# The end of a two-layer decoder kernel: the last residual add moved up, the final norm's scaling shared by VectorE, GpSimd and ScalarE

## The chip, the core and the metric

The kernel runs on one core of one Trainium2 chip. The metric is the device time of one execution in microseconds (us). The kernel before took 1159.1 us, the median of three executions (1158.9 to 1159.18). Inside a core the engines work side by side and wait for each other through semaphores: TensorE (PE) multiplies matrices into PSUM banks, VectorE (DVE) and ScalarE (ACT) work on rows of 128 partitions, GpSimd (POOL) does element-wise work between SBUF tiles, and SyncE (SP) issues the transfers between memory and SBUF.

## The reference, cut to what matters

The program is a decoder trunk of two layers for 512 tokens of width 1024, in float32. Each layer has an attention part and a squared-ReLU MLP, each added to the residual stream `x`. The last two steps are the ones that this change touches:

```python
        x = x + _mlp(_rmsnorm(x, norm_mlp[i]), w_mlp1[i], w_mlp2[i])
    return _rmsnorm(x, norm_final)

def _rmsnorm(x, g):
    xf = x.astype(jnp.float32)
    y = xf * lax.rsqrt(jnp.mean(xf * xf, axis=-1, keepdims=True) + EPS)
    return (y * g.astype(jnp.float32)).astype(x.dtype)
```

So each token's 1024 values are squared and summed, the sum gives one factor per token, and the output is value times factor times the norm weight of the column.

## The kernel before, in words

The residual stream lies in the tile `xT`. In the last MLP it is turned so that tokens lie on the partitions: `token_part(a, half)` (L605) is the part for token block `a` (128 tokens, a = 0 to 3) and column half 0 or 1 (512 columns). One output row block is therefore 128 partitions by 1024 columns, and half a block is 128x512. Below, "row 2" is token block 2, "1a" is its columns 0 to 511 and "1b" its columns 512 to 1023 for block 1, and so on.

The second matrix of the MLP is computed as seven products of quarter matrices, each in two PSUM banks (L899 to L919). VectorE adds each finished bank into `xT` (`product_added`, L2180, the add itself on L2196). Products 0 to 4 complete the column halves b of all four blocks, product 5 completes 0a and 1a, and product 6, the last, completes 2a (its first bank, `bank2`) and 3a (its second bank, `bank3`).

ScalarE then squares each completed half and sums it (`final_square`, L1519, the operation on L1523). When a block has both sums, a chain of small operations makes its factor: VectorE forms the mean and its reciprocal (`final_mean`, L2302 and L2303), ScalarE takes the square root (`root`, L1354), and VectorE refines it with three operations (`refined_root`, L2028 to L2030). Each of these waits for the one before. There are three such chains, called stages here: stage 0 for blocks 0 and 1 together, stage 1 for block 2, stage 2 for block 3. The factors lie in the small tile `fin`.

VectorE scales a finished block in one operation that multiplies by the factor and by the norm weight (`final_row`, L2308); the weight row `rstd_qk` comes by a transfer (L793). GpSimd and ScalarE share one half with it: GpSimd multiplies 3b by the weight (L2001), and ScalarE multiplies 3b by its factor (L1815, shown by the profile under the helper's line L1311). SyncE issues one store of 512 KB for each block, in the order 0, 1, 2, 3, each behind a wait for the block's scaling (L794 to L798), and then waits for all four.

The order on each engine is the order of the code: `last_group_end` (L2311) for VectorE, the last lines of the scalar and gpsimd blocks for the others. The program lets nothing overtake on an engine.

Of the kernel before, what the change touches and what calls it, by code (L numbers as in the profile page):

```python
# [28 lines left out]
ALU = mybir.AluOpType  # L29
# [3 lines left out]
P = 128  # L33
D = 1024
KT = D // P
S = 512
NQ = S // P
# [126 lines left out]
def trunk(nc, x, norm_mix_e, w_in_e, b_forget, sink_logits, w_out_e, norm_mix_o, w_in_o, norm_cq, norm_ckv,  # L164
          w_uq, w_ukv, w_out_o, norm_mlp, w_mlp1, w_mlp2, rel_bias, norm_final,
          c_onehot, c_fixed, c_rope, out):
    with ExitStack() as ctx:
        def sb(name, shape, dt=F32):
            return ctx.enter_context(nc.sbuf_tensor(name, shape, dt))

        def sem(name):
            return ctx.enter_context(nc.semaphore(name))
# [13 lines left out]
        xT = sb("xT", [P, KT, S])  # L186
# [32 lines left out]
        fin = sb("fin", [P, 4, NQ])  # L219
# [67 lines left out]
        otok = [praw[:, 0:1024], praw[:, 1024:2048], raw[:, 0, :], raw[:, 1, :]]  # L287
# [54 lines left out]
        final_squared = sem("final_squared")  # L342
        final_begun = sem("final_begun")
        gains_loaded_row = sem("gains_loaded_row")
        gain_taken = sem("gain_taken")
# [58 lines left out]
        fin_v = sem("fin_v")  # L404
        fin_a = sem("fin_a")
        fin_ready = sem("fin_ready")
# [95 lines left out]
        def pt_bank_of(j, i):  # L502

            banks = [b for _, b, _, _, _ in pt_parts(j)]
            return sum(1 for k in range(i) if banks[k + 1] != banks[k])
# [97 lines left out]
        gain_row = rstd_qk[:, :].rearrange("p (m c) -> p m c", m=KT)  # L603

        def token_part(a, half):  # L605

            return xT[:, 4 * half:4 * half + 4, P * a:P * (a + 1)]
# [5 lines left out]
        def squared_part(a, half):  # L613

            return (4 if half == 0 else 0) + a + 1
# [41 lines left out]
        def _(sp):  # L657
# [134 lines left out]
            sp.wait_ge(quarter_lo, HALVES * LAST_G + 13)  # L792
            sp.dma_start(rstd_qk[:, :], norm_final.rearrange("(o d) -> o d", o=1).to_broadcast([P, D])).then_inc(gains_loaded_row, 16)  # L793
            for a in range(NQ):  # L794
                sp.wait_ge(fin_v, a + 1)
                if a == NQ - 1:
                    sp.wait_ge(fin_a, 1)
                sp.dma_start(out[0, P * a:P * (a + 1), :], otok[a]).then_inc(out_stored, 16)  # L798
            sp.wait_ge(out_stored, 16 * NQ)

# [4 lines left out]
        def _(pe):  # L805
# [121 lines left out]
            def scores(j):  # L927
# [15 lines left out]
                if j == 2 * NH:  # L943
                    pe.wait_ge(dv_lo, 2)
                    pe.wait_ge(dk_taken, 1)
                    pe.wait_ge(kr_ready, 1)
                for i, (blk, b, col, width, _) in enumerate(units(j)):
                    if i == 0 or units(j)[i - 1][1] != b:
                        if j not in (0, 2 * NH):
# [359 lines left out]
        def _(act):  # L1309
            def copy(dst, src, scale=1.0):  # L1310
                return nc.scalar.activation(dst, src, ACT.Copy, scale=scale)  # L1311
# [23 lines left out]
            def f32(ap):  # L1335
                return ap.bitcast(F32)
# [15 lines left out]
            def root(norm, stage=0, cols=slice(0, NQ)):  # L1352
                act.wait_ge(rec_ready, NORMS.index(norm) + stage + 1)
                nc.scalar.activation(fin[:, 2, cols], fin[:, 1, cols], ACT.Sqrt).then_inc(root_ready, 1)  # L1354
# [164 lines left out]
            def final_square(a, half):  # L1519

                act.wait_ge(product_taken, BANKS_DONE * LAST_G + PARTS_TAKEN[(a // 2, half)] + a % 2 + 1)
                dump = square_dump[squared_part(a, half) - 1].rearrange("p (m c) -> p m c", m=4)
                nc.scalar.activation(dump, token_part(a, half), ACT.Square, accum_out=expsum[:, half, a:a + 1])\  # L1523
                    .then_inc(final_squared, 1)

            def mlp(layer, n0, norm):
                root(norm)
                for g in range(GROUPS):
                    fast_group(layer, n0, g)
# [196 lines left out]
            for c in range(2):  # L1726
                last = copy(bias_out[:, 512 * c:512 * (c + 1)], bank[1 + c][0:2 * NH, :])
# [20 lines left out]
            for r in range(32, P, 32):  # L1748
                last = copy(ki[1][r:r + 32, :], f32(ki[1][0:32, :]))
# [57 lines left out]
            final_square(1, 0)  # L1807
            root("final", 0, slice(0, 2))
            final_square(2, 0)
            root("final", 1, slice(2, 3))  # L1810
            final_square(3, 0)
            root("final", 2, slice(3, 4))
            act.wait_ge(fin_ready, 1)
            act.wait_ge(gain_taken, 1)
            copy(otok[3][:, 512:1024].rearrange("p (m c) -> p m c", m=4), token_part(3, 1), fin[:, 3, 3:4]).then_inc(fin_a, 1)  # L1815

# [2 lines left out]
        def _(pool):  # L1821
# [175 lines left out]
                split(n % 2, n)  # L1997
            mlp(N_MLP1, GROUPS)
            pool.wait_ge(gains_loaded_row, 16)
            pool.wait_ge(final_squared, squared_part(3, 1))  # L2000
            nc.gpsimd.tensor_tensor(token_part(3, 1), token_part(3, 1), gain_row[:, 4:8, :], ALU.mult).then_inc(gain_taken, 1)  # L2001

# [2 lines left out]
        def _(dve):  # L2007
            v = nc.vector
            own = Steps(dve, step_v)
# [11 lines left out]
                own.link(v.tensor_scalar(fin[:, 0, cols], sums, 1.0 / width, EPS, ALU.mult, ALU.add))  # L2021
                v.reciprocal(fin[:, 1, cols], fin[:, 0, cols]).then_inc(rec_ready, 1)

            def refined_root(norm, stage=0, cols=slice(0, NQ)):

                ms, b, y = fin[:, 0, cols], fin[:, 1, cols], fin[:, 2, cols]
                dve.wait_ge(root_ready, NORMS.index(norm) + stage + 1)
                own.link(v.scalar_tensor_tensor(b, y, -0.5, y, ALU.mult, ALU.mult))  # L2028
                own.link(v.tensor_tensor(b, b, ms, ALU.mult))
                own.link(v.scalar_tensor_tensor(fin[:, 3, cols], b, 1.5, y, ALU.add, ALU.mult))  # L2030

            def token_factors(norm):
                mean_squares(norm, bank[0][:, 0:NQ])
# [263 lines left out]
            def final_mean(stage, a0, a1):  # L2297

                dve.wait_ge(final_begun, 1)
                dve.wait_ge(final_squared, squared_part(a1 - 1, 0))  # L2300
                cols = slice(a0, a1)
                own.link(v.scalar_tensor_tensor(fin[:, 0, cols], expsum[:, 0, cols], 1.0 / D, fin[:, 2, cols], ALU.mult, ALU.add))  # L2302
                v.reciprocal(fin[:, 1, cols], fin[:, 0, cols]).then_inc(rec_ready, 1)  # L2303

            def final_row(a, half=range(2)):
                m = slice(4 * half[0], 4 * half[-1] + 4)
                dst = otok[a].rearrange("p (m c) -> p m c", m=KT)
                return v.scalar_tensor_tensor(dst[:, m, :], xT[:, m, P * a:P * (a + 1)], fin[:, 3, a:a + 1], gain_row[:, m, :],  # L2308
                                              ALU.mult, ALU.mult).then_inc(fin_v, 1)

            def last_group_end(G):  # L2311

                product_added(G, 5)
                dve.wait_ge(final_squared, NQ)
                v.tensor_scalar(fin[:, 2, :], expsum[:, 1, :], 1.0 / D, EPS, ALU.mult, ALU.add).then_inc(final_begun, 1)
                final_mean(0, 0, 2)
                refined_root("final", 0, slice(0, 2))
                dve.wait_ge(gains_loaded_row, 16)
                product_added(G, 6, (0,))
                final_row(0)  # L2320
                final_mean(1, 2, 3)
                refined_root("final", 1, slice(2, 3))
                final_row(1)
                product_added(G, 6, (1,))
                final_row(2)
                final_mean(2, 3, 4)
                refined_root("final", 2, slice(3, 4))
                v.tensor_copy(fin[:, 0, 3:4], fin[:, 3, 3:4]).then_inc(fin_ready, 1)
                final_row(3, (0,))

            def mlp(layer, n0, norm):
# [294 lines left out]
```

## Time and profile before

| what | value |
|---|---|
| execution times | 1159.18, 1158.9, 1159.1 us |
| profiled execution, first to last instruction (span) | 1157.1 us |
| PE / DVE / ACT / POOL busy, share of the span | 97% / 76% / 53% / 34% |
| mean granted clock of TensorE | 0.994 |
| last matmul starts | 1147.57 us |
| last VectorE and ScalarE instructions end | 1153.87 and 1153.97 us |
| stores: issue to landing | 2.6 us, four of 512 KB |

The profile gives the profiled execution's span, and no total of its own beside it; the medians of the executions lie 2.0 us above that span. The busy shares are averages over the whole program. The change touches only what happens after 1139 us, so the table's lower rows and the rows of the section below, which are all in microseconds from the span's start, are what there is to read.

### The profile page before, as it was taken

How to read it: one execution, taken by the hardware profiler on the slowest of the kernel's cores; microseconds unless marked ns; L12 is line 12 of the kernel's file. 1: busy time of each engine (PE TensorE's matmuls, PEld its weight loads, DVE VectorE, ACT ScalarE, POOL GpSimd, SP SyncE). 2: the span in 40 equal slices, each digit the busy share in tenths (PEclk: the TensorE clock that was granted, in tenths of full speed). 3: DMA queues.
4: the chain of work that ended last, by engine and by line, in shares of the span. 5: the costliest groups of instructions: out<-in, count | busy, mean ns of one | idle time of the engine just before them, and what ended most of it. 6: DMA issues, size and time to landing. Idle time of an engine off the chain costs nothing.

```text
span 1157.1 us, 16600 instructions
## 1 busy us (share of the span) xinstructions
PE 1120.7 (97%) x6077; PEld 947.0 (82%) x6077; DVE 877.5 (76%) x1450; ACT 614.8 (53%) x1093; POOL 387.8 (34%) x313
## 2 busy tenths in 40 slices
PE   7999998999999999999999999999999999999996
PEld 5788887788989989989967778888888888888885
DVE  5876778678768678668768999656778678787686
ACT  6677677455344354344566377864554453453443
POOL 2444333452131141140175455435521221311400
PEclk9999999999999999999999999999999999999998
DMA  5242341441332421422222100214421423315212
GB/s 166 77 114 80 111 121 50 146 128 55 138 99 56 169 86 46 172 73 72 82 55 73 37 2 19 67 44 149 125 74 71 153 68 137 103 51 182 73 37 91
DMA packets 142227, 105.56 MB, mean 91 GB/s; under 512 B 9078, under 2 KB 122017, under 8 KB 142162
## 3 DMA queue, kind: packets, MB, share of 16 engines
q1 hardware_dynamic: 140892, 104.61, 29.4%
q8 instruction: 35, 0.57, 0.2%
q10 hardware_dynamic: 1270, 0.13, 0.1%
q14 instruction: 30, 0.25, 0.1%
HBM read 102.56 MB, written 6.35 MB: 94 GB/s over the span
## 4 chain that ended last, share of the span: by engine, by line
PE 77%; DVE 14%; ACT 5%; issue 3%; POOL 1%; DMA 1%; SPq 0%; ACTq 0%; DVEq 0%; POOLq 0%
PE bank L810 24%; PE bank L811 23%; PE bank L812 23%; DVE score L2483 2%; DVE best L2479 1%; ACT probs L1557 1%; DVE probT_l L2015 1%; PE bank L1021 1%; PE bank L1019 1%; PE bank L1031 1%; ACT ur L1311 1%; PE bank L1032 1%; POOL wl L1823 1%; DVE xhl L2086 1%; DMA tbuf<-in_x 1%
## 5 line engine op out<-in xcount | busy, mean ns | idle before, releaser
L1823 POOL TENSOR_TENSOR wl<-raw,wh 128x512 fp32r<-128x512 f32 x213 | 288.4, 1377 | 597.9 <-ACT wh L1311 578.8
L810 PE MATMUL bank<-ur,wh 128*128 128x512 f32 (+1 forms) x624 | 237.9, 381 | 1.0 <-POOL wl L1823 0.9
L812 PE MATMUL bank<-ur,wl 128*128 128x512 f32 (+1 forms) x624 | 236.1, 378 | 0.0
L811 PE MATMUL bank<-ur,wh 128*128 128x512 f32 x560 | 218.1, 389 | 0.0
L1311 ACT ACTIVATE wh<-raw 128x1024 fp32r<-128x1024 f32 x107 | 111.9, 1053 | 127.3 <-PE bank L812 125.8
L810 PEld LDWEIGHTS bank<-ur,wh 128*128 128x128 f32 x624 | 117.5, 188 | 24.6 <-issue 3.4
L812 PEld LDWEIGHTS bank<-ur,wl 128*128 128x128 f32 x624 | 117.4, 188 | 22.0
L811 PE MATMUL bank<-xhl,wh 128*128 128x512 f32 (+2 forms) x360 | 134.1, 372 | 0.0
L810 PE MATMUL bank<-xhl,wh 128*128 128x512 f32 (+1 forms) x296 | 121.0, 409 | 4.4 <-DVE xhl L2086 3.3
L810 PE MATMUL bank<-ur 128*128 128x256 f32 (+3 forms) x352 | 118.2, 336 | 6.6 <-ACT probs L1557 2.6
L811 PEld LDWEIGHTS bank<-ur,wh 128*128 128x128 f32 x560 | 105.2, 188 | 21.6 <-issue 0.5
L812 PE MATMUL bank<-xhl,wl 128*128 128x512 f32 (+1 forms) x296 | 116.1, 392 | 0.0
L2196 DVE TENSOR_TENSOR xT<-bank,xT 128x512 f32<-128x512 f32 x112 | 74.4, 687 | 51.2 <-PE bank L812 51.1
L1311 ACT ACTIVATE ur<-tbuf 64x512 fp32r<-64x512 f32 (+3 forms) x132 | 75.9, 578 | 68.6 <-DVE tbuf L2223 33.1
L1557 ACT ACTIVATE probs<-bank,negmax 128x256 f32<-128x256 f32 (+3 forms) x128 | 63.2, 505 | 33.6 <-DVE negmax L2365 22.3
L810 PEld LDWEIGHTS bank<-ur 128*128 128x128 f32 x352 | 67.7, 192 | 13.8 <-issue 3.9
L812 PE MATMUL bank<-ur 128*128 128x256 f32 (+3 forms) x256 | 77.7, 304 | 0.0
L811 PEld LDWEIGHTS bank<-xhl,wh 128*128 128x128 f32 (+1 forms) x360 | 68.0, 189 | 11.7 <-issue 1.0
L810 PEld LDWEIGHTS bank<-xhl,wh 128*128 128x128 f32 (+1 forms) x296 | 55.5, 188 | 21.5 <-issue 6.2
L1311 ACT ACTIVATE ur<-probs 128x512 fp32r<-128x512 f32 (+4 forms) x66 | 41.1, 659 | 58.1 <-DVE probs L2230 36.5
L812 PEld LDWEIGHTS bank<-xhl,wl 128*128 128x128 f32 (+1 forms) x296 | 55.4, 187 | 12.8
L2211 DVE SCALAR_TENSOR_TENSOR mask_c<-bank,rstd 128x512 f32<-128x512 f32 x64 | 44.0, 688 | 22.7 <-PE bank L812 22.2
(290 smaller groups left out, 2521.3 us busy)
## 6 DMA issues: line engine op xcount, KB each, us to landing
raw<-in_w_mlp SPq DMA_DIRECT2D x64, 512.0 KB, 3.9
raw<-in_w_in_e SPq DMA_DIRECT2D x18, 512.0 KB, 3.7
probs<-in_w_mlp SPq DMA_DIRECT2D x16, 512.0 KB, 4.5
rstd_qk<-in_w_mlp SPq DMA_DIRECT2D x16, 512.0 KB, 3.7
sq<-in_w_mlp SPq DMA_DIRECT2D x16, 512.0 KB, 4.7
raw<-in_w_in_o SPq DMA_DIRECT2D x10, 512.0 KB, 3.8
raw<-in_w_out_e SPq DMA_DIRECT2D x8, 512.0 KB, 4.1
score<-in_w_mlp SPq DMA_DIRECT2D x8, 512.0 KB, 6.1
```

The costliest lines, as they stand in the source:

```text
L810: mm(dst, lhs[0], rhs[0], start=start, stop=False, skip_group_check=not check)
L811: mm(dst, lhs[0], rhs[1], start=False, stop=False, skip_group_check=not check)
L812: return mm(dst, lhs[1], rhs[0], start=False, stop=stop, skip_group_check=not check)
L1019: done = mm(dst, probs[:, slot, c:c + P], diag[slot][:, q:q + P], start=True, stop=True)
L1021: done = nc.tensor.transpose(dst, probs[:, slot, c:c + P], ident[:, :])
L1031: mm(out_q, stationary(kt), probT_h[:, pc:pc + nq], start=i == 0, stop=False, skip_group_check=not check)
L1311: return nc.scalar.activation(dst, src, ACT.Copy, scale=scale)
L1557: e = nc.scalar.activation(probs[:, slot, pc:pc + w], bank[b][:, col:col + w], ACT.Exp, bias=negmax[:, slot, blk:blk + 1], scale=sign, acc ...
L1823: return nc.gpsimd.tensor_tensor(dst, a, b, ALU.subtract)
L2196: v.tensor_tensor(x, t, x, ALU.add).then_inc(product_taken, 1)
L2211: v.scalar_tensor_tensor(u_scaled, pj(n)[:, :], 0.0, rstd[:, :], ALU.max, ALU.mult).then_inc(slab_taken, 1)
L2483: last = v.match_replace(score[:, c0:c0 + w], best8[:, blk - 1, :], score[:, c0:c0 + w], TAKEN)
```

## The change

VectorE: the add of product 6's second bank (3a) is taken ahead of the scaling of rows 1 and 2 and behind the small operations of stage 1's mean. VectorE scales only row 0, 1a and 3a. The last refining operation of each stage now signals ScalarE through `fin_ready`, and the copy that did so for stage 2 is gone.

GpSimd: instead of one half (3b) it multiplies four halves by the weight: 1b, 2b, 3b and 2a, each behind a wait for that half's sum of squares (the square reads what GpSimd then overwrites).

ScalarE: it scales 1b, the whole of row 2 and 3b instead of 3b alone. SyncE's waits follow, in the same order of stores.

```diff
             for a in range(NQ):
-                sp.wait_ge(fin_v, a + 1)
-                if a == NQ - 1:
-                    sp.wait_ge(fin_a, 1)
+                if a != 2:
+                    sp.wait_ge(fin_v, (1, 2, None, 3)[a])
+                if a:
+                    sp.wait_ge(fin_a, a)
                 sp.dma_start(out[0, P * a:P * (a + 1), :], otok[a]).then_inc(out_stored, 16)
...
+            def scaled_row(a, half=range(2)):
+
+                m = slice(4 * half[0], 4 * half[-1] + 4)
+                dst = otok[a].rearrange("p (m c) -> p m c", m=KT)
+                copy(dst[:, m, :], xT[:, m, P * a:P * (a + 1)], fin[:, 3, a:a + 1]).then_inc(fin_a, 1)
...
             final_square(2, 0)
+            act.wait_ge(gain_taken, 1)
+            act.wait_ge(fin_ready, 1)
+            scaled_row(1, (1,))
             root("final", 1, slice(2, 3))
             final_square(3, 0)
             root("final", 2, slice(3, 4))
-            act.wait_ge(fin_ready, 1)
-            act.wait_ge(gain_taken, 1)
-            copy(otok[3][:, 512:1024].rearrange("p (m c) -> p m c", m=4), token_part(3, 1), fin[:, 3, 3:4]).then_inc(fin_a, 1)
+            act.wait_ge(gain_taken, 4)
+            act.wait_ge(fin_ready, 2)
+            scaled_row(2)
+            act.wait_ge(fin_ready, 3)
+            scaled_row(3, (1,))
...
             pool.wait_ge(gains_loaded_row, 16)
-            pool.wait_ge(final_squared, squared_part(3, 1))
-            nc.gpsimd.tensor_tensor(token_part(3, 1), token_part(3, 1), gain_row[:, 4:8, :], ALU.mult).then_inc(gain_taken, 1)
+            for a, half in ((1, 1), (2, 1), (3, 1), (2, 0)):
+                pool.wait_ge(final_squared, squared_part(a, half))
+                nc.gpsimd.tensor_tensor(token_part(a, half), token_part(a, half), gain_row[:, 4 * half:4 * half + 4, :], ALU.mult)\
+                    .then_inc(gain_taken, 1)
...
-                own.link(v.scalar_tensor_tensor(fin[:, 3, cols], b, 1.5, y, ALU.add, ALU.mult))
+                last = v.scalar_tensor_tensor(fin[:, 3, cols], b, 1.5, y, ALU.add, ALU.mult)
+                if ready is None:
+                    own.link(last)
+                else:
+                    last.then_inc(ready, 1)
+                    dve.wait_ge(ready, stage + 1)
...
-                refined_root("final", 0, slice(0, 2))
+                refined_root("final", 0, slice(0, 2), fin_ready)
                 dve.wait_ge(gains_loaded_row, 16)
                 product_added(G, 6, (0,))
                 final_row(0)
                 final_mean(1, 2, 3)
-                refined_root("final", 1, slice(2, 3))
-                final_row(1)
                 product_added(G, 6, (1,))
-                final_row(2)
+                refined_root("final", 1, slice(2, 3), fin_ready)
                 final_mean(2, 3, 4)
-                refined_root("final", 2, slice(3, 4))
-                v.tensor_copy(fin[:, 0, 3:4], fin[:, 3, 3:4]).then_inc(fin_ready, 1)
+                final_row(1, (0,))
+                refined_root("final", 2, slice(3, 4), fin_ready)
                 final_row(3, (0,))
```

The diff moves instructions, so the order itself is shown for the two engines whose waits matter. First VectorE, from the add of product 6's first bank (`bank2`, completes 2a) on; `probs` and `raw` are the output tiles of rows 0, 1 and of rows 2, 3, `fin` and `expsum` the small tiles of factors and sums. Before:

```order
L2196 TENSOR_TENSOR xT<-bank2,xT 128x4x128 [waits product_done,gains_loaded_row,step_v]
L2308 SCALAR_TENSOR_TENSOR probs<-xT,fin,rstd_qk 128x1024
L2302 SCALAR_TENSOR_TENSOR fin<-expsum,fin 128x1 [waits final_squared,final_begun]
L2303 RECIPROCAL fin<-fin 128x1 [waits step_v]
L2028 SCALAR_TENSOR_TENSOR fin<-fin 128x1 [waits root_ready]
L2029 TENSOR_TENSOR fin<-fin 128x1 [waits step_v]
L2030 SCALAR_TENSOR_TENSOR fin<-fin 128x1 [waits step_v]
L2308 SCALAR_TENSOR_TENSOR probs<-xT,fin,rstd_qk 128x1024 [waits step_v]
L2196 TENSOR_TENSOR xT<-bank3,xT 128x4x128 [waits product_done]
L2308 SCALAR_TENSOR_TENSOR raw<-xT,fin,rstd_qk 128x1024
```

The same stretch of VectorE now, in which L2215 is the add, L2327 the scaling, L2321 and L2322 the mean and reciprocal, L2042 to L2044 the refinement:

```order
L2215 TENSOR_TENSOR xT<-bank2,xT 128x4x128 [waits product_done,gains_loaded_row,fin_ready]
L2327 SCALAR_TENSOR_TENSOR probs<-xT,fin,rstd_qk 128x1024
L2321 SCALAR_TENSOR_TENSOR fin<-expsum,fin 128x1 [waits final_squared,final_begun]
L2322 RECIPROCAL fin<-fin 128x1 [waits step_v]
L2215 TENSOR_TENSOR xT<-bank3,xT 128x4x128 [waits product_done]
L2042 SCALAR_TENSOR_TENSOR fin<-fin 128x1 [waits root_ready]
L2043 TENSOR_TENSOR fin<-fin 128x1 [waits step_v]
L2044 SCALAR_TENSOR_TENSOR fin<-fin 128x1 [waits step_v]
L2321 SCALAR_TENSOR_TENSOR fin<-expsum,fin 128x1 [waits final_squared,final_begun,fin_ready]
L2322 RECIPROCAL fin<-fin 128x1 [waits step_v]
L2327 SCALAR_TENSOR_TENSOR probs<-xT,fin,rstd_qk 128x512
```

The add of `bank3` has moved from behind row 1's scaling to behind the reciprocal of stage 1; row 2's scaling has left the engine, and row 1's is half as wide and stands behind stage 2's mean.

Second GpSimd, the end of its program: the last weight split of the MLP's loop, and what follows it, where `rstd_qk` is the weight row. Before:

```order
L1823 TENSOR_TENSOR wl<-raw,wh 128x512 [waits w_hi]
L1823 TENSOR_TENSOR wl<-raw,wh 128x512
L1835 REGISTER_ALU
L1835 COMPARE_AND_BRANCH
L2001 TENSOR_TENSOR xT<-xT,rstd_qk 128x4x128 [waits final_squared,gains_loaded_row]
L167 UNCONDITIONAL_BRANCH
```

The end of GpSimd's program now, with the same names:

```order
L1835 TENSOR_TENSOR wl<-raw,wh 128x512 [waits w_hi]
L1835 TENSOR_TENSOR wl<-raw,wh 128x512
L1847 REGISTER_ALU
L1847 COMPARE_AND_BRANCH
L2014 TENSOR_TENSOR xT<-xT,rstd_qk 128x4x128 [waits final_squared,gains_loaded_row]
L2014 TENSOR_TENSOR xT<-xT,rstd_qk 128x4x128 [waits final_squared] x3
L167 UNCONDITIONAL_BRANCH
```

Three further multiplications of 128x512 stand behind the first, each with its own wait for a sum of squares.

## Rows read from the trace of the kernel before

**Rows 1.** Timeline, 1143 to 1154 us: start us, us, engine, line, operation [idle before].

```profile
1143.28 0.63 ACT L1523 ACTIVATE score<-xT 128x512 f32<-128x512 f32 x1 [1.00 <-DVE xT L2196]
...
1144.84 0.17 DVE L2303 RECIPROCAL fin<-fin 128x2 f32<-128x2 f32 x1
...
1145.03 0.20 ACT L1354 ACTIVATE fin<-fin 128x2 f32<-128x2 f32 x1 [1.03 <-DVE fin L2303]
...
1145.27 0.16 DVE L2028 SCALAR_TENSOR_TENSOR fin<-fin 128x2 f32<-128x2 f32 x1 [0.27 <-ACT fin L1354]
...
1145.66 0.16 DVE L2030 SCALAR_TENSOR_TENSOR fin<-fin 128x2 f32<-128x2 f32 x1
...
1145.86 0.69 DVE L2196 TENSOR_TENSOR xT<-bank,xT 128x512 f32<-128x512 f32 x1
...
1146.47 1.28 DVE L2308 SCALAR_TENSOR_TENSOR probs<-xT,fin,rstd_qk 128x1024 f32<-128x1024 f32 x1
1146.58 0.63 ACT L1523 ACTIVATE sqsum<-xT 128x512 f32<-128x512 f32 x1 [1.35 <-DVE xT L2196]
...
1147.57 0.39 PE L812 MATMUL bank<-w_late_l,xhl 128*128 128x512 f32 x1
1147.66 0.15 DVE L2302 SCALAR_TENSOR_TENSOR fin<-expsum,fin 128x1 f32<-128x1 f32 x1
...
1150.06 0.69 DVE L2196 TENSOR_TENSOR xT<-bank,xT 128x512 f32<-128x512 f32 x1
...
1151.97 2.41 SPq L798 DMA_DIRECT2D out<-raw  x2
...
1153.13 0.74 DVE L2308 SCALAR_TENSOR_TENSOR raw<-xT,fin,rstd_qk 128x512 f32<-128x512 f32 x1
1153.25 0.72 ACT L1311 ACTIVATE raw<-xT,fin 128x512 f32<-128x512 f32 x1 [0.80 <-DVE fin L2328]
```

**Rows 2.** Transfers, 1152 to 1157.1 us: GB/s in 40 slices, and stores to landing.

```profile
GB/s 450 321 33 0 0 0 386 386 482 321 450 482 386 418 482 321 0 0 0 0 0 0 225 450 386 450 450 418 418 418 353 482 65 0 0 0 0 0 0 0
...
out<-raw SPq DMA_DIRECT2D x2, 512.0 KB, 2.6
```

**Rows 3.** Timeline, the GpSimd product of the tail, and VectorE beside it.

```profile
1143.49 1.29 POOL L2001 TENSOR_TENSOR xT<-xT,rstd_qk 128x512 f32<-128x512 f32 x1 [40.53 <-DMA rstd_qk<-in_norm_final]
...
1144.11 0.69 DVE L2302 SCALAR_TENSOR_TENSOR fin<-expsum,fin 128x2 f32<-128x2 f32 x1 [0.78 <-ACT score L1523]
```

**Rows 4.** Timeline, GpSimd and VectorE in the MLP, 1007 to 1012 us.

```profile
1007.75 2.73 POOL L1823 TENSOR_TENSOR wl<-raw,wh 128x512 fp32r<-128x512 f32 x2 [2.72 <-ACT wh L1311]
...
1008.23 1.10 DVE L2226 TENSOR_TENSOR tbuf<-tbuf,sqsum 128x256 f32<-128x256 f32 x1 [0.98 <-ACT sqsum L1466]
1009.37 1.40 DVE L2228 TENSOR_TENSOR probs<-tbuf 128x256 f32<-128x256 f32 x1
1010.80 0.43 DVE L2230 TENSOR_TENSOR probs<-sqsum,probs 128x256 f32<-128x256 f32 x1
```

**Rows 5.** Timeline, GpSimd and VectorE in the MLP, 834 to 840 us.

```profile
834.82 3.52 POOL L1823 TENSOR_TENSOR wl<-raw,wh 128x512 fp32r<-128x512 f32 x2 [2.43 <-ACT wh L1311]
...
835.31 1.89 DVE L2178 TENSOR_TENSOR probs<-score,probs 128x1024 f32<-128x1024 f32 x1
837.12 1.50 DVE L2223 TENSOR_TENSOR tbuf<-tbuf 128x256 f32<-128x256 f32 x1
```

**Rows 6.** Timeline, VectorE with one SBUF input, while GpSimd works.

```profile
617.71 1.26 POOL L1823 TENSOR_TENSOR ur<-strip_raw,ur 64x512 fp32r<-64x512 f32 x1 [2.35 <-ACT ur L1311]
...
618.75 0.18 DVE L2022 RECIPROCAL fin<-fin 128x4 f32<-128x4 f32 x1
...
1045.78 5.04 POOL L1823 TENSOR_TENSOR wl<-raw,wh 128x512 fp32r<-128x512 f32 x4 [24.42 <-ACT wh L1311]
1047.36 0.69 DVE L2196 TENSOR_TENSOR xT<-bank,xT 128x512 f32<-128x512 f32 x1 [1.38 <-PE bank L812]
```

**Rows 7.** Page, part 5: ScalarE copies of 128x1024, busy us, mean ns.

```profile
L1311 ACT ACTIVATE wh<-raw 128x1024 fp32r<-128x1024 f32 x107 | 111.9, 1053 | 127.3 <-PE bank L812 125.8
```

More of the change, by code:

```diff
@@ L2022, in mean_squares, with refined_root @@
                 v.reciprocal(fin[:, 1, cols], fin[:, 0, cols]).then_inc(rec_ready, 1)
-            def refined_root(norm, stage=0, cols=slice(0, NQ)):
+            def refined_root(norm, stage=0, cols=slice(0, NQ), ready=None):
                 ms, b, y = fin[:, 0, cols], fin[:, 1, cols], fin[:, 2, cols]
```

## The prediction

> **What bounds the kernel now.** The first view is the table of the profile section: TensorE is busy for 97% of the span, but its last matmul starts at 1147.57 us and would be over at 1147.96 [rows 1], with the span ending at 1157.1. The change touches only what follows the seventh product, so I read the timeline of the tail next. It is one chain through VectorE: refinement of the first factors (1145.27 to 1145.82), the add of 2a (1145.86), row 0 (1146.47 to 1147.75), stage 1, row 1, the add of 3a at 1150.06, row 2, stage 2, and last 3a at 1153.13 and, beside it, 3b on ScalarE from 1153.25 to 1153.97 [rows 1]. The add of 3a had its matmuls at 1147.96 and started 2.1 us later, behind row 1; that gap is what the new order could use. The third view is the transfers [rows 2]: the last store can be issued when 3b is done (1153.97); its data flow from slice 23 (1154.8, 0.83 later) to slice 33 (1156.1), full slices at 353 to 482, mean 425 GB/s, so 512 KB take 1.23 us; the span ends 1.0 us after the data. The fourth view is GpSimd against VectorE, which decides the case.
>
> **What a GpSimd multiplication does to VectorE.** The only one of the tail ran 1143.49 to 1144.78. A VectorE operation on two columns that started at 1144.11 took 0.69 us and ended at 1144.80, where its like took 0.15 [rows 3, 1]: it was held until GpSimd's was over. The MLP shows the same with larger pieces. Two GpSimd subtractions from 1007.75 end at 1010.48; VectorE's L2226, started at 1008.23, took 1.10 us and L2228, started 0.04 us after it ended, took 1.40, where the same shape took 0.43 just after them [rows 4]. So between two GpSimd operations VectorE gets one turn, and its next operation waits for the next GpSimd one. That holds with no gap on VectorE either: L2223 started at 837.12, 0.08 us before its forerunner's end, and took 1.50 us, because the second of two GpSimd operations, which had waited, went first [rows 5]. All those held read two SBUF tiles or columns. A reciprocal, which reads one, took 0.18 us, and an add of a PSUM bank 0.69 us, both inside GpSimd operations [rows 6].
>
> The Trainium skill (SBUF — State Buffer, section "Who interferes with whom") says that a VectorE instruction with two SBUF inputs and a GpSimd instruction that reads SBUF exclude each other for a whole instruction, whichever came first, and that one with a single SBUF input is not held outside the two-port modes. By that rule the four multiplications are a price on VectorE's chain, and the traces here agree (0.69 against 0.15 us). If its second half were wrong and the reciprocal were held too, the sum below would rise by about 0.2 us.
>
> **The change, step by step.** I build the new tail on the old times. Back to back a GpSimd operation takes 5.04 / 4 = 1.26 us [rows 6]. An operation that needs no wait starts 0.08 us before its forerunner's end (1145.86 + 0.69 against 1146.47), one that waits 0.03 to 0.04 us behind it.
>
> Stage 0. The first multiplication (now 1b) still starts at 1143.49, when the weight row lands, and the mean ends at 1144.80 as before. The sums of 2b and 3b are long there, so the second runs 1144.80 to 1146.06 and the third follows; neither existed before. The reciprocal (1144.84) and the root (1145.03) are not held. The first refinement, two SBUF inputs, starts at 1145.27 and is held until 1146.11; then the third multiplication goes, 1146.11 to 1147.37, and the second refinement is held until 1147.42. The fourth multiplication needs 2a's sum, which needs the add behind the refinement, so the last refinement is free: it starts at 1147.45 instead of 1145.66. Cost: 1.8 us on the chain.
>
> The add of 2a starts at 1147.65 (0.20 behind, as before), row 0 at 1148.26 (+0.61) and ends at 1149.54. ScalarE squares 2a from 1148.37 (+0.72, 1145.86 to 1146.58); its sum is usable 0.83 us later (1143.28 to 1144.11), 1149.20: the fourth multiplication waits there for row 0, which reads `xT` and the weight row. It goes first when row 0 is through, about 1149.45 to 1150.71, and stage 1's mean is held until 1150.76 (it would have ended at 1149.61). Cost: 1.15 us more.
>
> The reciprocal starts at 1150.79, the add of 3a at 1150.88. So the add that was taken ahead starts later than before (1150.06). Stage 1's refinement: 1151.49 to 1152.04 (three operations, 1145.27 to 1145.82 before). The square of 3a starts at 1151.60, stage 2's mean at 1152.43, the reciprocal at 1152.61, 1a at 1152.70, ending at 1153.44 (0.74 for 512 columns). Stage 2's root is at 1152.80 on ScalarE, its refinement behind 1a, 1153.36 to 1153.91, 3a from 1153.94 to 1154.68. ScalarE scales 1b by 1150.0, hidden; row 2 from 1153.0. A scaled 128x1024 is not in the trace. Between a plain copy of that size, 1.05 us [rows 7], and twice the scaled half, 1.44 [rows 1], I take 1.15 (the copy plus a tenth, what the scaled half's 0.72 has over the square's 0.63). So row 2 ends at 1154.15 and 3b at 1154.87. Removed: the small copy (0.2 us), row 2 and 1b on VectorE (1.28 + 0.54), which is what makes up for part of the 2.95.
>
> Stores. Row 1 can be issued at 1153.46, row 2 at 1154.2, row 3 at 1154.9: three in 1.4 us, where before they lay 2 us or more apart (row 2 at 1151.97 [rows 1]). Row 1's data start 0.83 us after its issue, 1154.29, and the three then queue: 3 x 1.25 = 3.75 us at the rate of one, to 1158.04, and the end is 1.0 us on, 1159.0. Row 3 alone would have been through at 1154.87 + 0.83 + 1.25 = 1156.95, so its date does not matter by 1.1 us; what ScalarE takes for row 2 is covered by the queue, up to that much. What decides is when 1a ends. The span goes from 1157.1 to 1159.0, +1.9 us; on the median, 1159.1 + 1.9 = 1161.0.
>
> The Trainium skill (SBUF — State Buffer, "The DMA setup-cost knee") gives a transfer 2 us plus its bytes over 436 GB/s, 3.2 us for 512 KB. The rows show 2.6 from issue to landing, so the measurement decides; its rate would make the three 0.15 us shorter.
>
> **Rivals.**
>
> *No holds on the small operations.* They move almost no data, and only one row shows one held, the other held ones being 256 columns or more. Then stage 0 stays, the add of 3a runs at 1148.02, 1a ends at 1150.58, 3b at 1151.9, 2.05 us earlier than now. The stores take back more than half: row 1's data from 1151.43, three behind each other to 1155.18, end 1156.2: 0.9 us faster, 1158.2. Here alone the change does what its title says. For it speaks nothing but the single row. 6%.
>
> *Fewer holds.* VectorE wins a turn that I gave to GpSimd; a hold less is worth 0.8 to 1.3 us. Time 1159.5 to 1160.3. Against it stand the 0.04 us of [rows 4] and [rows 5]. 14%.
>
> *Slower by more, through the queue of stores.* If three stores in one queue run at the lowest full slice, 353 GB/s [rows 2], each takes 1.49 us, 4.46 in all, and the end moves by 0.7 more: 1161.7. It decides from 1.4 us for each store (from there the loss is over 0.2%); a late 1a by 0.4 us, from hold times that I took too short, does the same. For it: no two stores overlap before, so the rate of a queue is not shown. Against: single ones already run with all slices full. 27%.
>
> **How the numbers follow.** The forecast (+1.5 to +2.3 us) has 53%, the rivals 6, 14 and 27. 0.2% of the time, 2.3 us, is about what a measurement of this kernel can tell from no change; the forecast, +1.9, lies inside it on the slower side. Slower by over 0.2%: most of the third rival, 26%. Within: 72%. Faster: none of the cases reaches it, even 3b's 2.05 us without any queue; 2%. The range goes from 1158.8, which leaves out the no-hold case, to 1161.9, the queue at its slowest with a little over.
>
> **What would show it.** In the profile after: four multiplications on GpSimd, three in a row from 1143.49; the first two refinements of stage 0 at about 0.85 and 1.3 us instead of 0.16; the add of 2a near 1147.65; stage 1's mean at 1.3 us; the add of 3a at 1150.9; the last three stores issued within 1.5 us and the data full from 1154.3 to 1158. Refinements at 0.16 us would prove the first rival, a gap between the stores' data would say that the queue isn't the end, and a fourth multiplication behind stage 1's mean would shorten the sum by 1.15 us.

## The result, and the profile after

The changed kernel took 1161.06 us (median of 12 executions, 1159.43 to 1162.2) against 1158.95 us for the kernel before (12 executions, 1157.37 to 1159.5). The ratio is 1.002, with a 95% interval of 1.0013 to 1.0027: about 2.1 us slower. The forecast was 1161.0.

The profiled spans differ by more, 1160.4 against 1157.1 us, so the first thing to read is where. The add that completes 1a, the last one that the change leaves alone, starts at 1142.56 us in the trace before and at 1144.23 in the one after: 1.67 us of the 3.3 had come by then. Nearly all of it comes at one place, shown by the windows of both traces (columns: stretch, length, busy us and count of PE, of its weight loads PEld, of DVE, ACT and POOL, granted clock of TensorE as a share of full speed, transfer share, GB/s). Before:

```profile
675.00:680.00 5.00, 5.00 (x34) 4.16 (x34) 5.00 (x12) 3.83 (x11) 4.70 (x4) 0.95 0.01 2
```

And the changed kernel:

```profile
675.00:680.00 5.00, 5.00 (x20) 3.46 (x19) 4.45 (x11) 3.82 (x12) 4.61 (x4) 0.66 0.00 2
```

The granted clock was 0.66 there instead of 0.95, 20 matmuls were running or started instead of 34, and the work behind it is 1.5 us late from then on. In windows of 1 us both traces drop to 0.50, the lower of the clock's two levels (1.2 instead of 2.4 GHz), near 672 us; the kernel before is back at 1.00 by 676 us, the changed one by 679. Nothing of the change is within 400 us of that place. So all readings below use the tail: from the start of the add that completes 1a to the end of the span. It was 14.54 us before and is 16.17 after, 1.63 us longer (the spans are read to a tenth, so each tail is good to 0.05 us). The remaining 0.5 us between that and the medians is taken up at the end.

The timeline of the changed kernel's tail on VectorE and GpSimd (start us, us, engine, line, operation, idle before) answers to [rows 1, 3]:

```profile
1144.23 0.69 DVE L2215 TENSOR_TENSOR xT<-bank,xT 128x512 f32<-128x512 f32 x1 [1.04 <-PE bank L813]
...
1145.13 3.79 POOL L2014 TENSOR_TENSOR xT<-xT,rstd_qk 128x512 f32<-128x512 f32 x3 [40.50 <-DMA rstd_qk<-in_norm_final]
...
1145.78 0.66 DVE L2321 SCALAR_TENSOR_TENSOR fin<-expsum,fin 128x2 f32<-128x2 f32 x1 [0.78 <-ACT score L1524]
1146.47 0.17 DVE L2322 RECIPROCAL fin<-fin 128x2 f32<-128x2 f32 x1
...
1146.91 0.78 DVE L2042 SCALAR_TENSOR_TENSOR fin<-fin 128x2 f32<-128x2 f32 x1 [0.27 <-ACT fin L1355]
1147.72 1.21 DVE L2043 TENSOR_TENSOR fin<-fin 128x2 f32<-128x2 f32 x1
1148.97 0.16 DVE L2044 SCALAR_TENSOR_TENSOR fin<-fin 128x2 f32<-128x2 f32 x1
1149.16 0.69 DVE L2215 TENSOR_TENSOR xT<-bank,xT 128x512 f32<-128x512 f32 x1
1149.77 1.27 DVE L2327 SCALAR_TENSOR_TENSOR probs<-xT,fin,rstd_qk 128x1024 f32<-128x1024 f32 x1
...
1150.69 1.48 POOL L2014 TENSOR_TENSOR xT<-xT,rstd_qk 128x512 f32<-128x512 f32 x1 [1.77 <-ACT sqsum L1524]
1150.96 1.22 DVE L2321 SCALAR_TENSOR_TENSOR fin<-expsum,fin 128x1 f32<-128x1 f32 x1
...
1152.30 0.67 DVE L2215 TENSOR_TENSOR xT<-bank,xT 128x512 f32<-128x512 f32 x1
...
1154.13 0.73 DVE L2327 SCALAR_TENSOR_TENSOR probs<-xT,fin,rstd_qk 128x512 f32<-128x512 f32 x1
...
1154.36 1.74 ACT L1312 ACTIVATE raw<-xT,fin 128x1024 f32<-128x1024 f32 x2
...
1155.52 0.99 SPq L799 DMA_DIRECT2D out<-raw  x2
```

Three multiplications run back to back from 1145.13 to 1148.92. The two first refinements, L2042 and L2043, take 0.78 and 1.21 us, and each ends with a multiplication; L2044, behind the last of the three, takes 0.16. The reciprocal between them, one SBUF input, takes 0.17. The fourth multiplication is ready at 1150.69, waits for row 0, and then holds stage 1's mean (1.22 us). The add of 3a (1152.30) is 8.07 us into the tail; before it was 7.50.

The stores, in GB/s in 40 slices from 1155 to 1160.4 us of the changed kernel, answer to [rows 2]:

```profile
GB/s 0 0 0 0 0 303 394 485 394 334 455 455 425 394 455 425 303 485 455 425 425 394 485 303 425 455 425 425 425 455 425 303 485 31 0 0 0 0 0 0
...
out<-raw SPq DMA_DIRECT2D x2, 512.0 KB, 3.5
out<-probs SPq DMA_DIRECT2D x1, 512.0 KB, 2.6
```

The data of three stores flow without a gap from 1155.7 to 1159.4, 1.57 MB in 3.7 us. The last two take 3.5 us (their median) from issue to landing instead of 2.6.

### The profile page after: what moved, and what is told of

Same layout as the page of the kernel before. It is cut to its first block, busy times and chain, and to the rows that moved or that the text cites. A ratio compares the mean times of both kernels' runs of the same rounds, so it can differ in the third digit from the quotient of the medians.

```text
span 1160.4 us, 16605 instructions
## 1 busy us (share of the span) xinstructions
PE 1121.0 (97%) x6077; PEld 946.7 (82%) x6077; DVE 878.3 (76%) x1448; ACT 616.8 (53%) x1095; POOL 391.8 (34%) x316
## 4 chain that ended last, share of the span: by engine, by line
PE 77%; DVE 14%; ACT 4%; issue 3%; POOL 1%; DMA 1%; SPq 0%; DVEq 0%; ACTq 0%; POOLq 0%
PE bank L811 24%; PE bank L813 23%; PE bank L812 23%; DVE score L2500 2%; DVE best L2496 1%; ACT probs L1564 1%; DVE probT_l L2029 1%; PE bank L1022 1%; PE bank L1020 1%; PE bank L1032 1%; ACT ur L1312 1%; PE bank L1033 1%; POOL wl L1835 1%; DMA score<-in_x 1%; DVE xhl L2105 1%
## 5 line engine op out<-in xcount | busy, mean ns | idle before, releaser
L2215 DVE TENSOR_TENSOR xT<-bank,xT 128x512 f32<-128x512 f32 x112 | 74.3, 684 | 51.1 <-PE bank L813 51.1
L811 PEld LDWEIGHTS bank<-ur 128*128 128x128 f32 x352 | 68.1, 194 | 13.8 <-issue 3.9
L812 PEld LDWEIGHTS bank<-xhl,wh 128*128 128x128 f32 (+1 forms) x360 | 67.5, 188 | 11.4 <-issue 1.0
L812 PE MATMUL bank<-ur 128*128 128x512 f32 (+3 forms) x160 | 61.4, 384 | 0.0
```

What stands on the lines that cost most here:

```text
L811: mm(dst, lhs[0], rhs[0], start=start, stop=False, skip_group_check=not check)
L812: mm(dst, lhs[0], rhs[1], start=False, stop=False, skip_group_check=not check)
L2215: v.tensor_tensor(x, t, x, ALU.add).then_inc(product_taken, 1)
```

## The experiments

The theory, called A: a VectorE operation with two SBUF inputs waits for a GpSimd operation that reads SBUF, however little it moves, and the three stores behind each other turn the late 1a into a late end. Its rivals: the new order and ScalarE's larger share cost the time themselves (B); small columns in SBUF are held whatever the inputs (D). Further rivals stand with the runs that test them. All tails, in us:

| kernel | start of the add that completes 1a | span | tail | expected by A |
|---|---|---|---|---|
| before | 1142.56 | 1157.1 | 14.54 | |
| changed | 1144.23 | 1160.4 | 16.17 | |
| e1, GpSimd's three multiplications left out | 1141.24 | 1154.8 | 13.56 | 13.4 to 13.5 |
| e2, small operations with a PSUM operand | 1144.14 | 1157.7 | 13.56 | 13.4 to 13.6 |
| e3, before with the add taken ahead | 1143.93 | 1158.2 | 14.27 | 14.4 to 14.6 |
| e4, before with three more multiplications | 1142.98 | 1160.2 | 17.22 | 16.9 to 17.3 |
| e5, new order, PSUM operand | 1142.75 | 1155.4 | 12.65 | 12.5 to 13.0 |
| e6, new order, SBUF operands | 1143.07 | 1157.3 | 14.23 | 13.8 to 14.4 |
| e7, changed, row 2's store halved | 1143.38 | 1159.1 | 15.72 | 15.6 |
| e8, before, PSUM operand | 1142.93 | 1156.9 | 13.97 | 14.0 to 14.1 |
| e9, e2's kernel once more | 1143.16 | 1156.7 | 13.54 | 13.56 |

**e1: the changed kernel without three of the multiplications.**

```diff
-            for a, half in ((1, 1), (2, 1), (3, 1), (2, 0)):
+            for a, half in ((3, 1),):
...
-            act.wait_ge(gain_taken, 4)
+            act.wait_ge(gain_taken, 1)
```

> The changed kernel with GpSimd's multiplications of 1b, 2b and 2a left out, so these halves of the output lack the norm weight; ScalarE scales them as before the edit. Measure: the tail, from the start of the add that completes 1a to the end of the span: 14.5 us in the kernel before, 16.2 in the changed one. Theory A (GpSimd's multiplications hold the small operations of VectorE): the first two refinements take 0.16 us instead of 0.78 and 1.21, stage 1's mean 0.16 instead of 1.22; the add of 3a comes 5.5 us into the tail instead of 8.1, 1a ends at 8.0, then three stores in one queue, tail 13.4 to 13.5. Rival B (the new order and the halves on ScalarE cost the time, GpSimd does not matter): tail 15.9 to 16.2, the small operations as long as in the changed kernel. Rival C (both in part): about 14.8.

The tail was 13.56 us, 2.61 under the changed kernel's and just above the 13.4 to 13.5 expected. VectorE, timeline of e1:

```profile
1143.99 0.16 DVE L2042 SCALAR_TENSOR_TENSOR fin<-fin 128x2 f32<-128x2 f32 x1 [0.27 <-ACT fin L1355]
1144.19 0.16 DVE L2043 TENSOR_TENSOR fin<-fin 128x2 f32<-128x2 f32 x1
...
1146.38 0.15 DVE L2321 SCALAR_TENSOR_TENSOR fin<-expsum,fin 128x1 f32<-128x1 f32 x1
...
1146.68 0.69 DVE L2215 TENSOR_TENSOR xT<-bank,xT 128x512 f32<-128x512 f32 x1
```

The three operations that were held take 0.16, 0.16 and 0.15 us, and the add of 3a comes 5.44 us into the tail. B falls: order and shares alone make the tail 0.98 us shorter than before; the multiplications cost 2.6 and turn that into 1.6 longer. Its last scaling ended 9.3 us into the tail against 11.4 before; of those 2.1 us only 1.0 is left at the end, since the three stores queue here too.

**e2: the same work, one operand in PSUM.** `fin_p` is an idle PSUM bank.

```diff
-                nc.scalar.activation(fin[:, 2, cols], fin[:, 1, cols], ACT.Sqrt).then_inc(root_ready, 1)
+                nc.scalar.activation((fin_p[:, 4:8] if norm == "final" else fin[:, 2, :])[:, cols], fin[:, 1, cols], ACT.Sqrt)\
+                    .then_inc(root_ready, 1)
...
-                own.link(v.scalar_tensor_tensor(b, y, -0.5, y, ALU.mult, ALU.mult))
-                own.link(v.tensor_tensor(b, b, ms, ALU.mult))
+                if norm == "final":
+                    y = fin_p[:, 4:8][:, cols]
+                    own.link(v.scalar_tensor_tensor(b, y, -0.5, ms, ALU.mult, ALU.mult))
+                    own.link(v.tensor_tensor(b, y, b, ALU.mult))
...
-                own.link(v.scalar_tensor_tensor(fin[:, 0, cols], expsum[:, 0, cols], 1.0 / D, fin[:, 2, cols], ALU.mult, ALU.add))
+                own.link(v.scalar_tensor_tensor(fin[:, 0, cols], expsum[:, 0, cols], 1.0 / D, fin_p[:, cols], ALU.mult, ALU.add))
...
-                v.tensor_scalar(fin[:, 2, :], expsum[:, 1, :], 1.0 / D, EPS, ALU.mult, ALU.add).then_inc(final_begun, 1)
+                v.tensor_scalar(fin_p[:, 0:4], expsum[:, 1, :], 1.0 / D, EPS, ALU.mult, ALU.add).then_inc(final_begun, 1)
```

> The changed kernel with all its work, but the small operations of the final norm have one operand in a PSUM bank instead of two in SBUF: the square root and the first half of the mean are written to PSUM. Theory A, in the form that what is held is an operation with two SBUF inputs: the small operations take 0.16 to 0.2 us each though GpSimd multiplies beside them; row 0 is held for 0.1 us at most by the second multiplication, the fourth one falls on the add of 3a, which is not held; 1a ends 8.0 us into the tail and the tail is 13.4 to 13.6 us (changed kernel 16.2). Rival D (any VectorE operation that writes or reads small columns in SBUF is held while GpSimd works, whatever its inputs): the refinements stay near 0.8 and 1.2 us, the tail near 16.2. Rival B (order alone costs): tail about 16.

Timeline of e2, GpSimd and VectorE:

```profile
1145.20 6.01 POOL L2016 TENSOR_TENSOR xT<-xT,rstd_qk 128x512 f32<-128x512 f32 x4 [40.66 <-DMA rstd_qk<-in_norm_final]
...
1145.69 0.16 DVE L2328 SCALAR_TENSOR_TENSOR fin<-expsum,bank 128x2 f32<-128x2 f32 x1 [0.79 <-ACT score L1526]
...
1146.29 0.16 DVE L2046 SCALAR_TENSOR_TENSOR fin<-bank,fin 128x2 f32<-128x2 f32 x1 [0.24 <-ACT bank L1356]
1146.48 0.16 DVE L2047 TENSOR_TENSOR fin<-bank,fin 128x2 f32<-128x2 f32 x1
...
1149.58 0.69 DVE L2222 TENSOR_TENSOR xT<-bank,xT 128x512 f32<-128x512 f32 x1 [0.47 <-PE bank L814]
```

All four multiplications are there, and the small operations inside them take 0.16 us each. D falls: what decides is the second SBUF input. The tail is 13.56 us, the same as without the multiplications, but partly for another reason: in e1 the multiplication that is left still holds stage 0's mean (0.73 us), here nothing does, and what that gains is lost again at the add of 3a, which now waits 0.47 us for its matmuls (the last line). Both kernels start that add 5.44 us into the tail.

Now it is GpSimd that waits: 6.01 us for four, against 5.04 in [rows 6]. The third of them alone took 2.28 us:

```profile
1147.70 2.28 POOL L2016 TENSOR_TENSOR xT<-xT,rstd_qk 128x512 f32<-128x512 f32 x1
```

Row 0 of VectorE, begun at 1147.57, took its turn first.

**e3: the early add alone, in the kernel before.**

```diff
-                refined_root("final", 1, slice(2, 3))
-                final_row(1)
                 product_added(G, 6, (1,))
+                refined_root("final", 1, slice(2, 3))
+                final_row(1)
```

> The kernel before with one edit: the add that completes 3a is taken ahead of the refinement of stage 1 and of row 1, as in the changed kernel; all scaling stays where it was. Theory A: the add starts 5.5 us into the tail instead of 7.5, but VectorE has the same work ahead of the last scaling, and stage 2's mean now stands behind row 2 with its sum long ready: 3a ends within 0.1 us of before, tail 14.4 to 14.6 us. Rival B (the new order costs by itself): tail 15 us or more. Rival E (the early add is where a gain would come from): tail under 14.

The tail was 14.27 us, 0.27 shorter than before, where I had expected no more than 0.1. Stage 1's first refinement in the kernel before stands behind an idle stretch (in brackets):

```profile
1148.28 0.16 DVE L2028 SCALAR_TENSOR_TENSOR fin<-fin 128x1 f32<-128x1 f32 x1 [0.27 <-ACT fin L1354]
```

The timeline of e3 has none there:

```profile
1149.24 0.16 DVE L2303 RECIPROCAL fin<-fin 128x1 f32<-128x1 f32 x1
1149.37 0.69 DVE L2196 TENSOR_TENSOR xT<-bank,xT 128x512 f32<-128x512 f32 x1
1149.44 0.20 ACT L1354 ACTIVATE fin<-fin 128x1 f32<-128x1 f32 x1 [0.73 <-DVE fin L2303]
...
1149.98 0.15 DVE L2028 SCALAR_TENSOR_TENSOR fin<-fin 128x1 f32<-128x1 f32 x1
```

In the kernel before VectorE stood idle for 0.27 us while ScalarE took stage 1's root. The add now covers that wait. So the edit named first in the change is worth 0.27 us in the kernel before, and nothing more.

**e4: the load alone, in the kernel before.** The products go to a tile that nobody reads.

```diff
+            for a, half in ((1, 1), (2, 1), (2, 0)):
+                pool.wait_ge(final_squared, squared_part(a, half))
+                nc.gpsimd.tensor_tensor(wl[:, a - 1, 512 * half:512 * half + 512].rearrange("p (m c) -> p m c", m=4),
+                                        token_part(a, half), gain_row[:, 4 * half:4 * half + 4, :], ALU.mult)
```

> The kernel before with three further multiplications on GpSimd, of the same halves and behind the same sums as in the changed kernel, written to a tile that nobody reads; VectorE, ScalarE and the stores are untouched. Theory A: stage 0's first two refinements are held for 0.62 and 1.05 us more, stage 1's mean for 1.07 us: 2.7 us more on the chain, and the stores still lie over 2 us apart, so the tail goes from 14.5 to 17.1 (16.9 to 17.3). Rival B (GpSimd does not matter): 14.5. Rival D would hold the reciprocals too: 17.4 or more.

Timeline of e4, VectorE:

```profile
1145.66 0.78 DVE L2032 SCALAR_TENSOR_TENSOR fin<-fin 128x2 f32<-128x2 f32 x1 [0.27 <-ACT fin L1354]
1146.47 1.21 DVE L2033 TENSOR_TENSOR fin<-fin 128x2 f32<-128x2 f32 x1
...
1149.71 1.22 DVE L2306 SCALAR_TENSOR_TENSOR fin<-expsum,fin 128x1 f32<-128x1 f32 x1
```

The same three holds to the hundredth, with nothing else changed, and a tail of 17.22 us: 2.68 more than before, against 0.62 + 1.05 + 1.06 = 2.73 read off the three rows. The reciprocal between them, with one SBUF input, took 0.17 us, so D, which wanted it held, fails here too. A stands from both sides: the load taken out gives 2.6 us back, the load put in costs 2.7.

**e5 and e6: a new order, without and with holds.** Row 1a is scaled in the time of stage 1's root, row 2 is shared by VectorE and ScalarE, and GpSimd's last multiplication waits for 1a. e5 has e2's PSUM operand besides.

```diff
-            for a, half in ((1, 1), (2, 1), (3, 1), (2, 0)):
+            for a, half in ((1, 1), (2, 1), (3, 1)):
                 pool.wait_ge(final_squared, squared_part(a, half))
+                if a == 3:
+                    pool.wait_ge(fin_v, 2)
...
-            scaled_row(2)
+            scaled_row(2, (1,))
...
                 final_mean(1, 2, 3)
+                final_row(1, (0,))
                 product_added(G, 6, (1,))
                 refined_root("final", 1, slice(2, 3), fin_ready)
                 final_mean(2, 3, 4)
-                final_row(1, (0,))
+                final_row(2, (0,))
```

> The changed kernel, rebuilt on what the first four runs showed. The small operations of the final norm have one operand in PSUM; row 1a is scaled right behind stage 1's reciprocal, in the time of ScalarE's square root; row 2 is shared (2a on VectorE behind stage 2's reciprocal, 2b on ScalarE), so 2a is no longer multiplied on GpSimd; GpSimd's third multiplication (3b) waits until 1a is scaled. Theory A: no small operation over 0.2 us; 1a ends 5.6 us into the tail (tail: from the start of the add that completes 1a to the end of the span), row 2's store is issued at 8.4, row 3's at 9.4, so only two stores touch in the queue; tail 12.7 us (12.5 to 13.0), 1.8 us under the kernel before (14.5) and 3.4 under the changed one; ratio to the kernel before 0.9984. Rival F (the three stores, not the engines, set the end from 13.5 us down): tail 13.4 or more. Rival B (order and halves cost by themselves): over 14.5.

> The same new order and shares as the run beside it, but with the small operations reading two SBUF operands, as in the changed kernel. Theory A: stage 0's first refinement is held by the second multiplication (0.8 us), the second is free because the third multiplication waits for 1a; that third one then holds stage 1's first refinement for 0.7 us; 1a ends at 6.7 us, 3a at 10.7, tail about 14.1 us (13.8 to 14.4). Rival D (the order alone was the fault, holds are minor): tail as in the run beside it, within 0.3 us. Rival B: 16 us.

e5 had a tail of 12.65 us and a time of 1157.67 us (11 executions, 1155.85 to 1158.92) against 1159.28 for the kernel before beside it (15): ratio 0.9985, interval 0.9976 to 0.9994. That is 0.15% faster than the kernel before, clear of the interval; the changed kernel wasn't timed beside it, but its own ratio was 1.002. e6, with the same order and two SBUF operands, had 14.23 us; its timeline shows the holds where they were expected:

```profile
1145.94 0.78 DVE L2043 SCALAR_TENSOR_TENSOR fin<-fin 128x2 f32<-128x2 f32 x1 [0.27 <-ACT fin L1354]
1146.75 0.16 DVE L2044 TENSOR_TENSOR fin<-fin 128x2 f32<-128x2 f32 x1
...
1150.09 1.26 POOL L2015 TENSOR_TENSOR xT<-xT,rstd_qk 128x512 f32<-128x512 f32 x1 [3.40 <-DVE probs L2328]
1150.46 0.91 DVE L2043 SCALAR_TENSOR_TENSOR fin<-fin 128x1 f32<-128x1 f32 x1
```

Moving a multiplication moves the hold: the second refinement of stage 0 is free now, and the first one of stage 1 is held instead. The holds are worth 1.58 us in this order (14.23 against 12.65). F, that the stores alone bound every version near 13.5, falls with e5: the stores of its rows 1 and 2 are issued 2.7 us apart, and never more than two touch, as the transfers of e5 show (GB/s in 40 slices from 1146 to 1155.4 us: the first run is rows 0 and 1, the second rows 2 and 3):

```profile
GB/s 0 0 0 0 0 0 0 0 0 87 418 418 418 436 401 436 401 436 401 436 175 0 0 0 0 261 471 383 453 383 453 384 453 383 471 366 0 0 0 0
```

**e7: half of row 2's store left out of the changed kernel.**

```diff
-                sp.dma_start(out[0, P * a:P * (a + 1), :], otok[a]).then_inc(out_stored, 16)
+                c = slice(0, D // 2 if a == 2 else D)
+                sp.dma_start(out[0, P * a:P * (a + 1), c], otok[a][:, c]).then_inc(out_stored, 16)
```

> The changed kernel with the store of row 2 cut to its first 512 columns, so half of that block of the output is missing; everything up to the stores is the same. Theory Q (the last three stores run behind each other in one queue and set the end): 256 KB less at 425 GB/s, the tail goes from 16.2 to 15.6 us. Rival (the last scaling sets the end): the tail stays at 16.2 us.

The tail was 15.72 us, 0.45 shorter; 256 KB at 425 GB/s are 0.62. The difference has a reason in its timeline: the weight row landed later against VectorE, the first multiplication started 1.04 us into the tail instead of 0.90, and the mean was held for 0.80 us instead of 0.66:

```profile
1144.42 3.78 POOL L2015 TENSOR_TENSOR xT<-xT,rstd_qk 128x512 f32<-128x512 f32 x3 [40.64 <-DMA rstd_qk<-in_norm_final]
1144.93 0.80 DVE L2322 SCALAR_TENSOR_TENSOR fin<-expsum,fin 128x2 f32<-128x2 f32 x1 [0.79 <-ACT score L1525]
```

With that 0.14 taken off it is 15.58. The stores' queue, not the last scaling, ends the changed kernel.

**e8: the kernel before, with the PSUM operand.** The edit is that of e2.

> The kernel before with nothing changed but the operands: the small operations of the final norm have one operand in PSUM. It takes away the one hold that the kernel before has (stage 0's mean, 0.69 us beside GpSimd's multiplication of 3b). Theory A: the mean takes 0.16 us, stage 0 is through 0.55 us earlier, but the add of 2a can then start only when its matmuls are done, 2.8 us into the tail against 3.3; tail 14.0 to 14.1 us (14.5 before). Rival G (the last chain has slack elsewhere, so a hold in stage 0 costs nothing by the end): 14.5.

Timeline of e8, VectorE:

```profile
1144.49 0.16 DVE L2309 SCALAR_TENSOR_TENSOR fin<-expsum,bank 128x2 f32<-128x2 f32 x1 [0.79 <-ACT score L1525]
...
1145.75 0.69 DVE L2203 TENSOR_TENSOR xT<-bank,xT 128x512 f32<-128x512 f32 x1
```

The mean took 0.16 us, the add of 2a started 2.82 us into the tail instead of 3.30, and the tail was 13.97, 0.57 us shorter. So the single hold that the kernel before had cost it about 0.5 us all the way to the end, and G falls. The rest comes from the roots of stages 1 and 2: ScalarE writes them into PSUM in 0.17 to 0.18 us instead of 0.20, and VectorE's idle stretch behind them is 0.24 instead of 0.27.

**e9: the kernel of e2 again, its time compared with that of the kernel before.**

> The changed kernel with one operand of each small operation in PSUM, this time in five rounds beside the kernel before. Its tail was 13.56 us in the first look, 1.0 under the kernel before, 2.6 under the changed one. Theory A: ratio to the kernel before 0.9991 (0.998 to 1.000), where the changed kernel had 1.002. Rival (the 2.1 us by which the changed kernel was slower lay partly outside the tail, as a cost of the change): ratio 0.9995 or more, since what lies outside the tail is not touched by this edit.

1158.42 us (11 executions) against 1158.99 (15): ratio 0.9999, interval 0.999 to 1.0008, and a tail of 13.54 us. The point is nearer to the rival's 0.9995 than to A's 0.9991, and the interval holds both. The timing alone doesn't decide; what can be said is at the end of the next section.

## Why the prediction was right

*The holds* were the first step, and they came as put: the first two refinements of stage 0 and the mean of stage 1 held, the last refinement free, the reciprocals and adds untouched. I had given 0.84, 1.3 and 1.3 us; they took 0.78, 1.21 and 1.22. I had let each held operation push the next multiplication back by some 0.05 us; the three took 3.79 us, 1.26 each, so a held two-column operation adds nothing that shows. That makes the add of 2a come 4.93 us into the tail, where the working had 5.09.

*The early add that is late* came as put: 8.07 us into the tail against 8.32 by the working and 7.50 before.

*Row 1a and the stores*: 1a ended 10.63 us into the tail (10.88 by the working), and the tail is 16.17 (16.44). The three stores ran at the rate of one, 3.7 us (3.75 by the working). ScalarE scaled row 2 from 1154.36, and its store was issued at 1155.52: 1.16 us, where the working took 1.15, though the queue would have hidden an error. One reading of the rows before was off without harm: the stores of rows 1 and 2 lay 1.8 us apart there, not "2 us or more", still well over the 1.23 us that one takes.

*The sum* was +1.9 us; the tail gave +1.63. The 0.27 us between them are the 0.16 of stage 0 and about 0.1 at the fourth multiplication, both from gaps that I had added. So the exact agreement of the time, 1161.06 against 1161.0, owes something to chance: the medians moved by 2.1 us.

*The rivals.* No holds on small operations: wrong, though its price was right, as e1 and e2 have it: 0.98 us under the kernel before, 0.9 by the working. Fewer holds: wrong, all three came. A slower queue: wrong; single slices fell to 303 GB/s, but 1.57 MB in 3.7 us is the 425 GB/s of one store. The mistake is in the expectation of e3, not in the sum: there I counted the early add as work that only changes its place, and it covers 0.27 us of waiting. The working had the add inside the wait for the root, so it contains that gain.

*What stays open*: the medians give +2.1 us for the change, the tail +1.63; for e9 they give −0.6 and the tail −1.0, for e5 −1.6 and −1.9. All three intervals hold the tail's figure, and all three medians lie 0.3 to 0.5 us on the slow side of it. What lies ahead of the tail moves by more than that with no edit at all: e2 and e9 are the same kernel, and their tails start at 1144.14 and 1143.16 us, with a granted clock of 0.83 and 0.91 over 660 to 680 us. For e9 the clock also accounts for part of the gap. Its mean was 0.993 to 0.995 in ten of the eleven executions of e9, but in only five of the fifteen of the kernel before; the medians of these ten and five are 1158.46 and 1159.25 us, and their difference, −0.8, lies nearer to the tail's −1.0. Whether the altered programs also lose some tenths ahead of the tail wasn't told apart.

## What to carry to other kernels

Work moved to GpSimd isn't free for VectorE: in this tail a VectorE operation with two SBUF inputs, even of two columns, waited for the GpSimd operation in progress (0.6 us or more of it were left each time), and in a dependent chain of such operations each link could wait for a new one. Look for GpSimd work beside such chains, and try one operand of the small operations in PSUM: it took 2.6 us away here and cost nothing that the tail shows. Before you give an engine at the end of a kernel less to do, look at what it feeds: three stores that came together here took their transfer time one after the other, so that of the 2.1 us by which e1 ended its last scaling earlier only 1.0 was left.

## What the runs showed of the hardware

The hold of one link was the whole rest of the GpSimd operation, though the VectorE one moved two columns: 0.78 and 1.21 us for 128x2, where the unheld one took 0.16. With a PSUM bank as one input there was none (e2: 0.16 us each, beside GpSimd's multiplications). The other direction shows too: GpSimd's fourth multiplication took 1.48 us instead of 1.26 behind row 0 in the changed kernel, the third one 2.28 in e2. Where only the last 0.17 us of a multiplication were left, as for row 0 in e2, no hold showed (1.28 us, as without it).

The granted clock fell to 0.50 near 672 us in both traces, not out of dense matmuls but behind a pause of 2.59 us in which TensorE waited for ScalarE. It stayed there until about 675.5 us in one and 678.4 in the other, and the difference was worth 1.5 us, as much as the change itself and no part of it. The pause alone doesn't decide: e1 has the same 2.59 us there, and its clock stayed at 1.00. The kernel before also has a stretch of lowered clock between 12 and 20 us (0.66 over its first 4 us, 0.91 over the rest), where the changed kernel stayed at 1.00.
